# The scan of a RWKV-7 mixer: crossed head pairs at the inversion, and another order of state and preparation

### What does this kernel compute?

```python
def _wkv_step(S, inp):
    r, w, k, v, kk, a = inp
    sk = jnp.einsum('dbhvk,dbhk->dbhv', S, kk)
    S = S * w[..., None, :] - sk[..., None] * (kk * a)[..., None, :] + v[..., None] * k[..., None, :]
    y = jnp.einsum('dbhvk,dbhk->dbhv', S, r)
    return S, y
...
    s_ctx, y_ctx = wkv_bidir(s0, *rc[:6])
    _, y_lat = wkv_bidir(s_ctx, *rl[:6])
```

### What was edited?

Pairs 2 and 3 ("crossed") keep X on the other half of the partitions than their direction, so that their z and x take the squares off the diagonal; the order of the pairs is 0, 2, 1, 3. The results lie in two tiles of two banks. The direct product also makes the untransposed copy, which VectorE masks from PSUM in place of abi in SBUF, and ScalarE evicts a level in two copies. The old state's work and the next step's preparation stand at other places between the levels. In the context's chunks the half of the products that leads to outputs is left out. The level masks come a second time with the halves swapped.

```diff
-        B = [m.ps(f"B{n}") for n in range(8)]
+        B = [m.ps(f"B{n}") for n in range(4)]
+        R = [m.ps(f"R{g}", 1024) for g in range(2)]
...
+        TURNS = (0, 2, 1, 3)
+        X_AT, XT_AT = (0, 1, 6, 7), (2, 3, 4, 5)
+
+        def crossed(p):
+
+            return p >= HP // 2
+
+        def at(p, d):
+
+            return K[1 - d if crossed(p) else d]
+
+        def spot(g, half, n, rows):
+
+            return R[g][rows, half * 512 + n * C:half * 512 + (n + 1) * C]
+
+        def two_banks(g, n):
+
+            return R[g][:].rearrange("p (o h t) -> p o h t", o=2, t=C)[:, :, n:n + 2]
...
             def p_lora(c, s):
                 wait(pe, "lora_now", c, 1, 1)
-                wait(pe, "y_copied", c - 2, 2, 2)
-                if isinstance(c, int) and c == 1:
-                    wait(pe, "a_masked", 0, 4, 2)
+                wait(pe, "a_masked", c - 1, 4, 4)
                 ready()
                 for i, up in ((0, w_up), (1, a_up)):
                     for d in range(2):
-                        mm = pe.matmul(B[i][K[d], :], lnow[K[d], i, :], up[K[d], :], start=True, stop=True)
+                        mm = pe.matmul(B[2 + i][K[d], :], lnow[K[d], i, :], up[K[d], :], start=True, stop=True)
...
-                    for p in range(HP):
+                    for p in TURNS:
                         for d in range(2):
-                            mm = pe.matmul(B[6 + g][K[d], hd(p)], abi[K[d], g, p], eye[K[d], :], start=True, stop=True)
+                            pe.matmul(spot(g, 0, p, K[d]), abi[K[d], g, p], eye[K[d], :], start=True, stop=True)
+                            mm = pe.matmul(spot(g, p // 2, 4 + p % 2, at(p, d)), eye[K[d], :], abi[K[d], g, p], start=True, stop=True)
...
-                    for p in range(HP):
+                    for p in TURNS:
                         for d in range(2):
-                            mm = pe.matmul(B[4 + g][K[d], hd(p)], abi[K[d], g, p], dd[K[d], g, 0, p], start=True, stop=True)
+                            mm = pe.matmul(spot(g, p // 2, p % 2, at(p, d)), abi[K[d], g, p], dd[K[d], g, X_AT[p]], start=True, stop=True)
...
+                    for p in TURNS:
+                        for d in range(2):
+                            here, xt = at(p, d), XT_AT[p]
+                            if l < 5:
+                                pe.matmul(spot(g, p // 2, 2 + p % 2, K[d]), dd[here, g, xt], w[here, g, p], start=True, stop=True)
+                                mm = pe.matmul(spot(g, 0, 4 + p, here), w[here, g, p], dd[here, g, xt], start=True, stop=True)
+                            else:
+                                mm = pe.matmul(spot(g, p // 2, 4 + p % 2, K[d]), w[here, g, p], dd[here, g, xt], start=True, stop=True)
+                    mm.then_inc(q["d_sum"], 1)
+
+            def parts(c):
+
+                return 1 if isinstance(c, int) and c < NC else 2
+
+            def s_v(c, s, more, par):
+
+                if par == 0:
+                    if more:
...
+                for a in range(parts(c)):
                     for p in range(HP):
-                        if l < 5:
-                            for d in range(2):
...
+                            mm = pe.matmul(B[par][K[d], a * W2 + p * C:a * W2 + (p + 1) * C], ak[s][K[d], par, p, a],
+                                           V[s][K[d], hd(2 * p + par)], start=(a == 0 and p == 0), stop=False, skip_group_check=True)
+                if par == 1:
+                    mm.then_inc(q["v_sum"], 1)
...
                 for p in range(HP):
-                    for a in range(2):
+                    for a in range(parts(c)):
...
                 if more:
                     wait(pe, "a_masked", c + 1, 4, 4)
+                if prep:
+                    wait(pe, "pre_done", c + 2, 2, 2)
...
             def iteration(c, s, state, more):
                 r_direct(c, s)
                 if state:
-                    s_v(c - 1, 1 - s, True)
+                    s_v(c - 1, 1 - s, True, 0)
                 r_z(c, s, 1)
                 if state:
+                    s_v(c - 1, 1 - s, True, 1)
+                r_x(c, s, 1)
+                if state:
                     s_old(c - 1, 1 - s)
-                r_x(c, s, 1)
                 r_z(c, s, 2)
+                if more:
+                    p_lora(c + 1, 1 - s)
+                r_x(c, s, 2)
                 if state:
-                    s_u(c - 1, 1 - s, True)
-                r_x(c, s, 2)
+                    s_u(c - 1, 1 - s, True, more)
                 r_z(c, s, 3)
                 if state:
                     s_s(c - 1, 1 - s)
-                    s_y(c - 1, 1 - s)
                 r_x(c, s, 3)
                 if more:
-                    p_lora(c + 1, 1 - s)
+                    p_cum(c + 1, 1 - s)
                 r_z(c, s, 4)
+                if state:
+                    s_y(c - 1, 1 - s)
+                if more:
+                    p_dec(c + 1, 1 - s)
                 r_x(c, s, 4)
-                if more:
-                    p_cum(c + 1, 1 - s)
                 r_z(c, s, 5)
                 r_x(c, s, 5)
                 if more:
-                    p_dec(c + 1, 1 - s)
                     p_turn(c + 1, 1 - s)
                     products(c + 1, 1 - s)
...
                     if l < 5:
-                        act.copy(dd[:, g].rearrange("p a h t -> p (a h t)"), B[6 + g][:]).then_inc(q["d_copied"], 1)
+                        act.copy(fl(dd[:, g, 0:6]), R[g][:, 2 * C:8 * C])
+                        act.copy(fl(dd[:, g, 6:8]), R[g][:, 512 + 2 * C:512 + 4 * C]).then_inc(q["d_copied"], 1)
                     else:
                         wait(act, "u_sum", c - 1, 1, 1)
-                        act.copy(fl(tT[:, g]), B[6 + g][:, W2:]).then_inc(q["d_copied"], 1)
+                        act.copy(tT[:, g].rearrange("p (o h) t -> p o h t", o=2), two_banks(g, 4)).then_inc(q["d_copied"], 1)
...
             def iteration(c, s, state, more):
                 if more:
                     a_lora(c + 1, 1 - s)
+                a_level(c, s, 1)
                 if state:
                     a_g(c - 1, 1 - s)
-                a_level(c, s, 1)
+                a_level(c, s, 2)
                 if state:
                     a_u(c - 1, 1 - s)
-                a_level(c, s, 2)
+                if more:
+                    a_th(c + 1, 1 - s)
+                a_level(c, s, 3)
+                if more:
+                    a_exp(c + 1, 1 - s)
+                    a_dec(c + 1, 1 - s)
+                a_level(c, s, 4)
                 if state:
                     a_y(c - 1, 1 - s)
-                a_level(c, s, 3)
-                if more:
-                    a_th(c + 1, 1 - s)
-                a_level(c, s, 4)
-                if more:
-                    a_exp(c + 1, 1 - s)
                 a_level(c, s, 5)
                 if more:
-                    a_dec(c + 1, 1 - s)
                     a_turn(c + 1, 1 - s)
...
+            def mask(n):
+
+                return bc(level[:, :, n], 2, HP // 2)
+
+
             def d_first(c, s):
                 wait(dve, "d_sum", c - 1, 10, 10)
                 for g in range(2):
-                    wait(dve, "abi_done", c, 2, g + 1)
-                    dve.tensor_tensor(dd[:, g, 1], abi[:, g], bc(level[:, 6], 1, HP), ALU.mult).then_inc(q["dt0"], 1)
-                for g in range(2):
                     wait(dve, "adir", c, 2, g + 1)
-                    dve.tensor_tensor(dd[:, g, 0], h3(B[6 + g][:, 0:W2]), bc(level[:, 0], 1, HP), ALU.mult).then_inc(q["d0"], 1)
+                    pairs = dd[:, g].rearrange("p (o h) t -> p o h t", o=4)
+                    dve.tensor_tensor(pairs[:, 0:4:3], R[g][:, 0:W2].rearrange("p (o h t) -> p o h t", o=2, t=C),
+                                      bc(bc(level[:, 0, 0], 1, 2), 1, 2), ALU.mult).then_inc(q["d0"], 1)
+                    dve.tensor_tensor(pairs[:, 1:3], two_banks(g, 4), mask(6), ALU.mult).then_inc(q["dt0"], 1)
...
-                    dve.tensor_tensor(w[:, g], h3(B[4 + g][:, 0:W2]), bc(level[:, l], 1, HP), ALU.mult).then_inc(q["w_done"], 1)
+                    dve.tensor_tensor(w[:, g].rearrange("p (o h) t -> p o h t", o=2), two_banks(g, 0), mask(l), ALU.mult).then_inc(q["w_done"], 1)
...
                 if more:
+                    d_pre(c + 1, 1 - s)
                     d_unit(c + 1, 1 - s)
                 d_level(c, s, 3)
                 if state:
                     d_state(c - 1, 1 - s)
                 if more:
-                    d_pre(c + 1, 1 - s)
+                    d_less(c + 1, 1 - s)
                 d_level(c, s, 4)
                 if more:
                     d_akk(c + 1, 1 - s)
-                    d_less(c + 1, 1 - s)
...
-    con["level"] = lv
+    con["level"] = np.stack([lv, np.concatenate([lv[C:], lv[:C]], 0)], 1)
```

More of the change, by code:

```diff
@@ L776, in scan @@
         causal = m.sb("causal", [P, HP, 2, C])
-        level = m.sb("level", [P, 7, C])
+        level = m.sb("level", [P, 2, 7, C])
         eye = m.sb("eye", [P, C])
```

(32 more changed lines are left out.)

### What does the profiler show before the change?

One profiled execution on the slowest core, in us unless ns is written; L12 is line 12 of the kernel. 1 busy time (PEld: TensorE's weight loads), 2 busy tenths in 40 slices (PEclk: granted clock), 3 DMA queues, 4 the chain that ended last, 5 costly groups with the idle time before them and its releaser, 6 DMA issues. The chain is left out here.

```text
span 2988.4 us, 65544 instructions
## 1 busy us (share of the span) xinstructions
PE 2509.9 (84%) x23967; PEld 1388.2 (46%) x23968; DVE 1427.9 (48%) x2181; ACT 768.4 (26%) x1303; POOL 641.7 (21%) x630
## 2 busy tenths in 40 slices
PE   7899999754888888888478762999999999999855
PEld 2444555343777777777234331333333333333322
DVE  4455322475555655555377764333333333333346
ACT  0111111101333333333223220233223332332223
POOL 1000000043434433332134432100100010000053
PEclk9999999976999999999789885999999999999978
DMA  6344211202011111110654424557994379688777
GB/s 246 134 140 140 76 63 48 99 0 75 21 28 31 39 32 32 32 35 18 258 137 123 141 67 176 201 211 258 402 402 174 127 276 393 237 356 338 281 301 282
DMA packets 129270, 480.29 MB, mean 161 GB/s; under 512 B 15992, under 2 KB 49144, under 8 KB 108858
## 3 DMA queue, kind: packets, MB, share of 16 engines
q1 hardware_dynamic: 59306, 315.03, 29.2%
q0 software_dynamic: 27696, 101.56, 9.5%
q10 hardware_dynamic: 42080, 60.89, 5.4%
HBM read 386.62 MB, written 90.80 MB: 160 GB/s over the span
## 5 line engine op out<-in xcount | busy, mean ns | idle before, releaser
L2130 PE MATMUL ex_S<-ex_wgu,ex_xT 128*64 x1280 | 565.2, 594 | 1.9 <-issue 1.0
L336 PE MATMUL prj_acc<-early_hT,prj_w 128*128 128x512 f32 (+1 forms) x1024 | 411.3, 561 | 10.1 <-DVE early_hT L448 10.1
L2130 PEld LDWEIGHTS ex_S<-ex_wgu,ex_xT 128*64 128x64 f32 x1280 | 175.0, 137 | 364.6 <-issue 364.6
L2152 PE MATMUL ex_O<-ex_wd,ex_hidT 128*64 x640 | 294.3, 603 | 20.0 <-ACT ex_hidT L2190 13.7
L2154 PE MATMUL ex_O<-ex_wd,ex_hidT 128*64 128x512 f32 x640 | 294.7, 603 | 0.0
L336 PEld LDWEIGHTS prj_acc<-early_hT,prj_w 128*128 128x128 f32 x1024 | 193.2, 191 | 210.9 <-issue 195.7
L2132 PE MATMUL ex_S<-ex_wgu,ex_xT 128*64 128x512 f32 x640 | 284.0, 597 | 0.0
L2202 ACT COPY ex_wd<-ex_wd 128x2048 f32 x80 | 152.1, 1901 | 510.2 <-issue 435.2
L2132 PE MATMUL ex_S<-route_wgu,ex_xT 128*64 128x512 f32 x640 | 281.2, 592 | 0.0
L2330 DVE COPY ex_y<-ex_O 128x512 f32<-128x512 f32 x160 | 110.7, 692 | 246.7 <-PE ex_O L2154 246.7
L991 PE MATMUL sc_B<-sc_dd,sc_w 64*64 64x64 f32 x3200 | 186.3, 220 | 14.3 <-issue 8.8
(11 more groups left out here) (395 smaller groups left out, 4406.4 us busy)
## 6 DMA issues: line engine op xcount, KB each, us to landing
ex_wgu<-in_w_e_gu SPq DMA_DIRECT2D x64, 2048.0 KB, 9.9
ex_wd<-in_w_e_down SPq DMA_DIRECT2D x64, 1024.0 KB, 10.7
eslots<-ex_y ACTq DMA_DIRECT2D x80, 512.0 KB, 7.6
prj_wa<-in_w_ada POOLq DMA_DIRECT2D x16, 1024.0 KB, 5.1
eslots<-mg_zf SPq DMA_DIRECT2D x32, 512.0 KB, 8.6
prj_w<-in_w_in SPq DMA_DIRECT2D x27, 512.0 KB, 3.4
sc_rk<-u SPq DMA_DIRECT2D x80, 128.0 KB, 3.1
mod_w<-in_w_ada SPq DMA_DIRECT2D x4, 2048.0 KB, 14.5
```

The lines of the kernel that those rows point to most:

```text
L336: mm = pe.matmul(acc[s][:, b:b + tn], w[s][:, k, :], hT[:, k, t0:t0 + tn], start=(k == 0), stop=(k == KD - 1))
L2130: pe.matmul(S[s][0:C, :], xT[s][:, k, 0:C], wgu[:, bass.ds(n % GU, 1), k, :].rearrange("p o f -> p (o f)"), start=(k == 0), stop=(k == KD ...
L2152: pe.matmul(bank[0:C, :], hidT[:, k, 0:C], wd[:, bass.ds(n % DN, 1), k, at].rearrange("p o d -> p (o d)"), start=(k == 0), stop=(k == 1))
```

### What were the times without the change?

| what | value |
|---|---|
| median of 3 runs | 3000.82 us (2991.99 to 3000.96) |
| the profiled execution's own time, its span | 2989.94 us, 2988.4 us |
| TensorE busy, share of the span | 2509.9 us, 84% |
| VectorE busy | 1427.9 us, 48% |
| ScalarE busy | 768.4 us, 26% |
| GpSimd busy | 641.7 us, 21% |
| products of the scan's inversion, first to last | 744.8 to 1418.2 us |
| from one step's first z to the next one's | 1084.44 to 1117.07 us |

### Did it help?

About level: a run takes 0.44% less time than it did.

The changed kernel takes 2987.65 us (median of 20 runs, 2969.37 to 3000.61) beside 3001.77 us of the kernel before, timed alongside; the ratio is 0.9956, 95% interval 0.9945 to 0.9968. It is faster by 0.44%, some 13 us, where 92 + 4 us were forecast.

The account below looks back on a forecast made before the run. The prediction took TensorE as the scan's limit, at 32.6 us a step; 4.6 us a step, 92 us over 20 steps, plus 4 us from the context chunks gave 2905 us, range 2870 to 2955.

Parts of the forecast that it names:

- a z product: In the scan: z products (five levels of 16) go to all four squares, 32 ns each for 58, saving 0.42 us a level.
- a level's x: x of levels 1 to 4: 12 of 32 products still on each diagonal square; 1.40 us for 1.87, saving 0.47 x 4.
- the doubled direct product: In each scan step: the direct product doubles and costs TensorE 0.47 us more.
- an eviction 0.75 us: ScalarE's eviction of 512 columns splits into 384 and 128: from 0.59 us to an estimated 0.75 us.
- the first z: VectorE masks abi from PSUM at about 0.4 us, not 0.96, bringing the first z some 1.2 us forward.
- alpha has lost its wait: In each scan step: the exponentials come a level earlier, so alpha loses its 0.94 us wait.
- The row from which the pace on four squares was read: Profile row of the kernel before: 62 records in 1.12 us, read as 32 ns a product over all four squares.
- the 3.9 us that the prediction's sum takes off a step: TensorE's product time per scan step: savings in z and x less the doubled direct product, about -3.9 us.
- 4.6 us a step, 92 us over 20 steps: Whole scan: net saving taken after product savings, earlier first z and alpha, and some waits.
- part of the gain turns into waits between the engines: Per level: less product time than its chain z, mask, x, eviction, so some gain becomes waits; earlier preparation fills the rest.
- Leaving out the context's output halves: Context chunks without output halves: 4 us saved in all.
- The feared way to slower: Repeated products on one square stall TensorE in x and direct: about 70 ns each, 2.8 us a step, 3035 us; slower 0.05.

### Why was the prediction wrong?

The prediction took TensorE's pace for the limit, and the paces that it priced are in the trace after the change: a z product takes 32 ns over four squares for 58 ns on two, a level's x 1.40 us, the doubled direct product 1.42 us, an eviction 0.75 us; the first z comes 1.26 us sooner after the direct product, and alpha has lost its wait. (The row from which the pace on four squares was read, 62 records in 1.12 us, gives 30 ns and not 32 when the last one's 0.2 us is taken off, as was done for the other; that moves the sum little.) Over the whole scan TensorE's busy time fell by 55.6 us, less than 20 times the 3.9 us that the prediction's sum takes off a step; what makes the difference stays open.

What failed is the step from that sum, "-3.9 us" a step on TensorE, to the time: "I take 4.6 us a step, 92 us over 20 steps". It took off something for waits between the engines, and nothing for the supply of instructions: that TensorE always has its next instruction was taken for granted. The faster pace had been read from 62 records, which is less than a block of instructions. A float32 product is four instructions, so a block of 256 holds 64 products, which four squares finish in about 2.1 us; in a dense stream the next block came 3.7 us after the one before. Measured by itself, a stream of such products without any wait ran at 57.6 ns each on four squares, with a stall of 1.36 to 1.91 us after every 64, and at 62.5 ns on two. The old pace on the diagonal was already just about the pace of the supply, and a pace above it is paid back as a stall.

The supply of instructions is the main cause of the measured outcome: TensorE's busy time in the scan fell by 55.6 us, and its idle time for want of instructions ("issue" in the profile) rose by 54.9 us, 51 of them in stalls at block borders (65.9 us for 14.9) and 4 at the loop's back branch. With the crossing alone undone the kernel took 3006.76 us for 2987.65: products that are 71 us shorter are worth 14 to 19 us of time, as 34 us went into idle time for want of instructions and 17 into waits for other engines. With the inversion's operands in bf16, which takes half of its instructions away and shortens its products too, the kernel took 2912.61 us.

The deduction that the prediction did make, that part of the gain turns into waits between the engines, came out only in part: the crossing alone lengthened TensorE's waits for other engines by 17 us, but with the rest of the change they fell from 64.0 to 44.7 us.

The Trainium skill describes the mechanism in "Runtime: NRT & Kernel Launch", section "Instruction fetch mechanics": instructions are fetched in blocks of 16 KiB, 256 of them. The trace agrees with it in the packets' 16,384 bytes and in stalls at multiples of 256. The same section of the Trainium skill calls the cost of crossing a 16 KiB boundary "mostly hidden"; in the dense stream on four squares it was 1.36 to 1.91 us for each of 13 blocks in a row, and the measurement decides.

Smaller steps. The forecast counted the doubled direct product by its time alone; it also brings 64 more instructions a step, a quarter of a block. Leaving out the context's output halves was put at 4 us; putting them back cost 11 to 13 us, with an interval of about 8 us to either side; over three context steps the traces show 2.1 us a step. Crossing and halves together then give more than the net gain, so the rest of the change (the new order, the doubled direct product, the split evictions) cost something like 14 us by difference, and no run separated these. The gain is not spread evenly: the eight steps in the middle, most of them in the loop, got longer, 36.3 us each for 35.5 before (1048.70 to 1338.72, and 1058.77 to 1342.73, between updates of the state), while the first steps are shorter (three of the context in 90.6 for 98.9 us). In those eight steps "issue" rose from 21.6 to 51.7 us, while TensorE's busy time fell by 17.6 us. At the loop's back branch TensorE waits up to 5.2 us for 4.2 before, four times in the scan. The feared way to slower, products on one square that block those on another, did not come: the x products ran in the 1.40 us that four independent squares need.

The sign was there before the change: 16.2 us of "issue" at four places of the loop, and 8.8 us in 15 pieces of up to 1.2 us in the middle of x, where no wait stands. A reader who had asked what ends those would have found the blocks.

### What carries over to other kernels?

Before pricing a faster pace for many small TensorE products, count instructions: in a dense stream a block of 256 came 3.7 us after the one before (3.45 to 4.01 us), so 64 float32 products of four instructions each did not pass faster than some 58 ns apiece once the first blocks were used up, although the array ran each 64 in 2.1 us. Fewer instructions for the same work is what to try then: operands whose product is two instructions (with bf16 the kernel took 2912.61 us, though the products got shorter too), more columns to a product (256 products of 256 columns ran without a stall), products left out. An idle time "issue" in the middle of a group of products, at multiples of 256 instructions, is the sign to look for. A pace read from fewer records than a block holds is not yet a pace of the kernel.

### What did the runs show of the hardware?

- The start of a stream is no guide to its pace: the stretch of 1024 products on four squares ran 333 matmul records, with as many weight loads, in 7.65 us before its first stall. For most of that time, from 731 to 736 us, the clock was granted at 0.50 (1.2 GHz); from then on, at 1.00 (2.4 GHz), a block came every 3.45 to 4.01 us.
- A block's packet itself takes mostly 0.9 to 1.4 us in the scan of the kernel after (median 0.97, longest 2.27); the stalls inside groups of products end another 1.3 to 1.5 us later. In the dense stream the DMA engines were idle but for these packets (4 GB/s), and each packet started 1.0 to 1.4 us after TensorE had begun with the block before. With 256 columns to a product, where a block lasts about 7 us, the packets were some 7 us apart as well: they follow the use of the blocks. So the limit is the round trip and not the bandwidth.
- 64x64 products on four squares do run independently, even where the program puts two on the same square one after the other: the 32 products of a level's x, with 12 on either diagonal square, took 1.40 us, 12 times the 117 ns that a square needs for one (two diagonal squares together take 58 ns a product). "TensorEngine Tiling (Array Packing)" of the Trainium skill says in "Key Properties" that different tiles can load weights and multiply in parallel; the trace agrees, by the same 1.40 us.
